# Expert stage seated in 11 blocks of 32 tokens, native fp32 products in four column tiles

**Profile.** The page is one execution under the profiler, slowest core; times in us unless marked ns, Lnnn a source line. Parts: engine busy times, 40 slices in busy tenths (PEclk is TensorE's granted clock), DMA queues, the critical chain, the costliest instruction groups (busy, mean ns, idle before and its releaser), DMA issues.

```text
span 2202.3 us, 31326 instructions
## 1 busy us (share of the span) xinstructions
PE 2074.1 (94%) x13208; PEld 1803.7 (82%) x13208; DVE 1342.5 (61%) x1294; ACT 1134.0 (51%) x1458; POOL 455.4 (21%) x308
## 2 busy tenths in 40 slices
PE   6999988999999999899999898999999988999997
PEld 5899977999899989799989676877777876877775
DVE  5766436566655565656663477566666457565665
ACT  4675445656466554456644345454454345554553
POOL 2584000377057400017631000000000100000000
PEclk9999999999999999699999998999999998999999
DMA  9887522697678656168857304688888405788875
GB/s 319 301 299 233 195 96 87 227 302 265 220 266 280 214 169 189 37 214 285 290 168 219 115 1 182 242 309 328 306 307 288 163 1 192 256 307 316 327 285 190
DMA packets 224348, 494.95 MB, mean 225 GB/s; under 512 B 10824, under 2 KB 167608, under 8 KB 199472
## 3 DMA queue, kind: packets, MB, share of 16 engines
q1 hardware_dynamic: 200608, 410.20, 54.3%
q0 software_dynamic: 23328, 81.71, 10.9%
q10 hardware_dynamic: 272, 1.05, 0.1%
HBM read 485.53 MB, written 12.10 MB: 226 GB/s over the span
## 4 chain that ended last, share of the span: by engine, by line
PE 85%; DVE 8%; ACT 3%; DMA 2%; issue 1%; PEldq 0%; DVEq 0%; PEld 0%; SPq 0%; ACTq 0%
PE psum L1022 82%; DVE nrm L2122 1%; DMA ring<-in_ffn_w_up 1%; DVE low L2122 1%; DMA ring<-in_ffn_w_gate 1%; PE psum L1629 1%; DVE nrm L2242 1%; DVE xl L2122 1%; DVE x L2445 1%; ACT wh L1719 1%; PE psum L1275 1%; PE psum L1091 1%; PEldq L685 0%; DVE nrm L2216 0%; DVE aux L2122 0%
## 5 line engine op out<-in xcount | busy, mean ns | idle before, releaser
L2122 DVE TENSOR_TENSOR low<-ring,wh 128x2048 fp32r<-128x2048 f32 (+2 forms) x338 | 819.6, 2440 | 501.6 <-ACT wh L1719 497.5
L1719 ACT ACTIVATE wh<-ring 128x2048 fp32r<-128x2048 f32 (+2 forms) x338 | 640.8, 1903 | 423.0 <-PE psum L1022 226.9
L1022 PE MATMUL psum<-xh,wh 128*128 128x256 f32 (+1 forms) x1848 | 521.5, 282 | 16.8 <-DVE xl L2122 9.9
L1022 PE MATMUL psum<-xl,wh 128*128 128x256 f32 (+1 forms) x1848 | 521.2, 282 | 0.0
L1022 PE MATMUL psum<-xh,low 128*128 128x256 f32 (+1 forms) x1848 | 519.3, 281 | 0.0
L1022 PEld LDWEIGHTS psum<-xh,wh 128*128 128x128 f32 (+1 forms) x1848 | 350.0, 189 | 23.6 <-issue 16.9
L787 POOL TENSOR_TENSOR big<-big 128x1024 f32<-128x1024 f32 x144 | 307.0, 2132 | 235.9 <-ACT big L1816 228.0
L1022 PEld LDWEIGHTS psum<-xl,wh 128*128 128x128 f32 (+1 forms) x1848 | 348.2, 188 | 1.9
L1022 PEld LDWEIGHTS psum<-xh,low 128*128 128x128 f32 (+1 forms) x1848 | 348.6, 189 | 0.4
L1022 PE MATMUL psum<-wh,xh 128*128 128x256 f32 (+4 forms) x816 | 260.1, 319 | 4.2 <-DVE xl L2122 4.0
L1022 PE MATMUL psum<-wh,xl 128*128 128x256 f32 (+4 forms) x816 | 259.6, 318 | 0.0
(11 more groups left out here) (350 smaller groups left out, 2293.3 us busy)
## 6 DMA issues: line engine op xcount, KB each, us to landing
ring<-in_moe_w_gate SPq DMA_DIRECT2D x64, 1024.0 KB, 5.7
ring<-in_moe_w_up SPq DMA_DIRECT2D x64, 1024.0 KB, 6.1
ring<-in_moe_w_down SPq DMA_DIRECT2D x64, 1024.0 KB, 5.7
big<-in_ada_w POOLq DMA_DIRECT2D x48, 1024.0 KB, 7.2
ring<-in_ffn_w_gate SPq DMA_DIRECT2D x44, 1024.0 KB, 6.0
ring<-in_ffn_w_up SPq DMA_DIRECT2D x44, 1024.0 KB, 5.8
ring<-in_ffn_w_down SPq DMA_DIRECT2D x44, 1024.0 KB, 5.3
ring<-in_mlstm_w_in SPq DMA_DIRECT2D x16, 1024.0 KB, 5.6
```

The source lines that it names most:

```text
L1022: return pe.matmul(out_, lhsT, rhs, start=start, stop=stop, **kw)
L1719: act.activation(wh[n % PARTS][:, 0:w], ring[SLOT_OF[n]][:, 0:w], ACT.Copy).then_inc(high, 1)
L2122: return dve.tensor_tensor(out_, a, b, op)
```

**Starting point.**

| quantity | before |
|---|---|
| time, median of 3 runs (range) | 2202.9 us (2196.07 to 2202.91) |
| profiled execution, its own time | 2204.07 us |
| its span | 2202.3 us |
| granted TensorE clock, mean | 0.967 |
| PE busy | 2074.1 us (94%) |
| VectorE (DVE) busy | 1342.5 us (61%) |
| ScalarE (ACT) busy | 1134.0 us (51%) |
| DMA moved | 494.95 MB, mean 225 GB/s |
| chain that ended last | PE 85%, DVE 8%, ACT 3%, DMA 2% |

**Task.**

```python
N_EXPERTS = 16
N_GROUPS = 4
EXPERTS_PER_GROUP = N_EXPERTS // N_GROUPS
TOP_K = 2
D_EXPERT = 512
...
def grouped_moe(h, router_w, router_b, w_gate, w_up, w_down):
    ...
    aff = jax.nn.sigmoid((xf @ router_w).astype(jnp.float32))
    biased = (aff + router_b.astype(jnp.float32)).reshape(T, N_GROUPS, EXPERTS_PER_GROUP)
    grp_score = jnp.sum(lax.top_k(biased, TOP_K)[0], axis=-1)
    g_sel = jnp.argmax(grp_score, axis=-1)
    local = lax.top_k(biased[tok, g_sel], TOP_K)[1]
    expert = g_sel[:, None] * EXPERTS_PER_GROUP + local
    w = aff[tok[:, None], expert]
    w = w / jnp.sum(w, axis=-1, keepdims=True)
    ...
    def expert_block(args):
        xb, e = args
        hid = jax.nn.silu(xb @ w_gate[e]) * (xb @ w_up[e])
        return hid @ w_down[e]
```

**Change tried.** Each group gets one block of 32 seats, and what does not fit goes to seven further blocks that are given to the groups at run time. The 11 blocks make three windows of 128, 128 and 96 seats. A window's blocks are multiplied in four column tiles (three in the last), each tile with its own group's weights as the moving operand, in native fp32. A step loads one half of one matrix for the same expert index of all four groups, 4 pieces in a fixed order; a layer has 24 steps. The first window reads the loaded pieces. For the seven further blocks the weights are copied on chip, by a group number read from memory, into fixed buffers: two halves a step, five copies a half by VectorE and two by ScalarE. No weights are split in this stage. Loads no longer wait for the router, and the stage uses eight slots. Not shown: the seat rows' copies, the turning and weighting of hidden rows by window, the return of outputs to token rows, and the extra constants.

```diff
-WINDOWS = 5
-SLOTS_ALL = WINDOWS * P
-BLOCKS = 20
-HALF = P // 2
+WINDOWS = 3
+TILE = 32
+COPIES = 7
+COPIES_DVE = 5
+SEATS = (4 + COPIES) * TILE
+STEPS = [(q, which, half) for q in range(4) for which in "gud" for half in range(2)]
...
+        assert ring_addr == big_addr - 4 * SLOT * RING
+        experts_raw = nc.alloc_sbuf_tensor_at("experts_raw", [P, 8 * SLOT], F32, offset=ring_addr)
+        seated = nc.alloc_sbuf_tensor_at("seated", [P, 3 * D], F32, offset=xh_addr)
+        onehot_all = nc.alloc_sbuf_tensor_at("onehot", [P, TT * W3], F32R, offset=xh_addr + 4 * 3 * D)
+        copied_at = ([wh_addr + 4 * D * i for i in range(4)] + [wide_addr + 4 * D * i for i in range(3)],
+                     [wide_addr + 4 * D * i for i in (3, 4, 5)] + [big_addr + 4 * D * i for i in (6, 7)]
+                     + [hh_addr, hh_addr + 4 * D])
+        copied = [[nc.alloc_sbuf_tensor_at(f"copied{b}_{d}", [P, D], F32, offset=at) for d, at in enumerate(row)]
+                  for b, row in enumerate(copied_at)]
...
         SLOT_OF, PREVIOUS, USES = [], [], []
         for kind, _, more in stream:
-            slots = RING + 1 if kind == "moe" else RING
-            for _ in range(6 * E if kind == "moe" else 3 * more if kind == "ffn" else 1):
-                last = [max((n for n, at in enumerate(SLOT_OF) if at == i), default=-1) for i in range(slots)]
-                i = last.index(min(last))
+            for m in range(6 * E if kind == "moe" else 3 * more if kind == "ffn" else 1):
+                last = [max((n for n, at in enumerate(SLOT_OF) if at == i), default=-1) for i in range(RING + 3)]
+                i = m % 8 if kind == "moe" else last.index(min(last[0:RING]))
                 PREVIOUS.append(last[i])
                 SLOT_OF.append(i)
                 USES.append(SLOT_OF.count(i))
...
             def load(n, src, shape):
                 if USES[n] > 1:
                     sp.wait_ge(piece_used, PREVIOUS[n] + 1)
+                    copies = copies_of(PREVIOUS[n])
+                    if copies:
+                        sp.wait_ge(copied_act, copies)
+                        sp.wait_ge(copied_dve, copies)
                 sp.dma_start(slot(n, shape), src).then_inc(loaded[SLOT_OF[n]], 16)
...
-                    sp.wait_ge(order_set, what + 1)
-                    group = []
-                    for m, which, q, half in moe_order():
-                        if q == len(group) < 4:
-                            group.append(sp.value_load(order[0:1, q:q + 1], min_val=0, max_val=3))
-                        load(n + m, moe_piece(which, what, half, group[q % 4] * 4 + q // 4),
+                    for m in range(6 * E):
+                        _, which, half = STEPS[m // 4]
+                        if m == 5:
+                            sp.wait_ge(turn_low, 4 * (TURNS[what] - 1))
+                        load(n + m, moe_piece(which, what, half, m % 4 * 4 + STEPS[m // 4][0]),
                              DN if which == "d" else GUM)
                     n += 6 * E
...
+        GATE_BANK, UP_BANK, DOWN_BANK, TURN_BANK = (0, 2, 4), (1, 3, 5), (0, 6, 4), (6, 7, 3)
+        GATHER_BANK = (2, 3, 4, 6, 7, 2, 3, 6)
+        seats_in = (P, P, SEATS - 2 * P)
+        seated_x = seated[:, 0:KT * SEATS].rearrange("p (k j) -> p k j", k=KT)
+        onehot = onehot_all[:, :].rearrange("p (t j) -> p t j", t=TT)
+        raw_pieces_of = experts_raw[:, :].rearrange("p (s g b n) -> p s g b n", s=2, g=4, b=2)
...
+        def window_done(eng, n0, k, S, r):
+
+            if r == 0:
+                eng.wait_ge(piece_used, n0 + 4 * S + 4)
+            elif r == 1:
+                eng.wait_ge(second_done, len(STEPS) // 2 * k + S // 2 + 1)
+            else:
+                eng.wait_ge(copies_used, 2 * len(STEPS) * k + 2 * S + 2)
...
-            def gather(k, part):
+            def gather(k):
+
+                pe.wait_ge(rows_low, 2 * k + 2)
+                pe.wait_ge(slots_set, 3 * k + 2)
+                for kt in range(KT):
+                    if kt == 5:
+                        pe.wait_ge(seated_dve, 4 * k + 1)
+                    elif kt == 6:
+                        pe.wait_ge(seated_act, 4 * k + 1)
+                    elif kt == 7:
+                        pe.wait_ge(seated_act, 4 * k + 2)
+                    for t in range(TT):
+                        for rows in (rows_h, rows_l):
+                            last = mm(psum[:, GATHER_BANK[kt], 0:SEATS], rows[:, t, kt * P:(kt + 1) * P],
+                                      onehot[:, t, 0:SEATS], t == 0 and rows is rows_h, t == TT - 1 and rows is rows_l)
                     last.then_inc(gathered, 1)
...
-                def gate_up(q):
...
-                                    if w < 4:
-                                        last = three(psum[:, banks[w == 1], :], window_x(w, kt),
-                                                     both(piece, slice(0, P), i, slice(0, FE)), kt == 0, kt == KT - 1)
-                                    else:
-                                        for c in range(2):
-                                            seats = slice(HALF * c, HALF * (c + 1))
-                                            last = mm(psum[seats, banks[0], 0:256], x4[:, kt, seats],
-                                                      slot(n, GUM)[:, i, :].rearrange("p (q h s) -> p h q s", h=2, s=2)
-                                                      [:, c], kt == 0, kt == KT - 1)
...
-                def down(q):
-                    for half in range(2):
-                        n = n0 + moe_index("d", q, half)
-                        if unsplit(q):
-                            piece_in(n)
-                        else:
-                            split_in(n)
-                        piece = parts(n, DN)
-                        for w in windows_of(q):
-                            if half == 0:
-                                pe.wait_ge(moe_low, b0 + block_of(q, w) + 1)
-                                if before(q, w) >= 0:
-                                    pe.wait_ge(moe_added, a0 + before(q, w) + 1)
-                            h = [a[w == 1][:, :, :].rearrange("p f t -> p (f t)") for a in (hh, hl)]
-                            for i in range(2):
-                                f = 2 * half + i
-                                if w == 4:
-                                    last = small_down(small_hidden, slot(n, DN), f, slice(0, 512), YA[0])
-                                    continue
-                                for side in range(2):
-                                    last = three(psum[:, YA[w == 1] + side, :],
-                                                 both(h, slice(0, P), slice(f * P, (f + 1) * P)),
-                                                 both(piece, slice(0, P), i, slice(side * 512, (side + 1) * 512)),
-                                                 f == 0, f == 3)
-                        last.then_inc(piece_used, 1)
-
...
+                def weights_at(S, r, tile, i):
+
+                    shape = DN if STEPS[S][1] == "d" else GUM
+                    if r == 0:
+                        return slot(n0 + 4 * S + tile, shape)[:, i, :]
+                    per = shape[0] // 2
+                    buffer = copied[i // per][4 * (r - 1) + tile]
+                    return buffer[:, :].rearrange("p (i n) -> p i n", i=per)[:, i % per, :]
+
+                def products(S, r, units):
+
+                    q, which, half = STEPS[S]
+                    for i in units:
+                        for tile in range(4 if r < 2 else 3):
+                            rows = slice(TILE * tile, TILE * (tile + 1))
+                            weights = weights_at(S, r, tile, i)
+                            if which == "d":
+                                f = 2 * half + i
+                                for side in range(2):
+                                    last = mm(psum[rows, DOWN_BANK[r] + side, :],
+                                              hidden_columns[r][:, f * P + TILE * tile:f * P + TILE * (tile + 1)],
+                                              weights[:, 512 * side:512 * (side + 1)], f == 0, f == 3)
                             else:
+                                kt, bank = KT // 2 * half + i, (GATE_BANK if which == "g" else UP_BANK)[r]
+                                seats = slice(P * r + TILE * tile, P * r + TILE * (tile + 1))
+                                last = mm(psum[rows, bank, :], seated_x[:, kt, seats], weights, kt == 0, kt == KT - 1)
                     return last
 
+                def ready(S, r):
+
+                    q, which, half = STEPS[S]
+                    if which == "g" and q == 0 and r == 0:
+                        pe.wait_ge(seated_act, 4 * k + 2 + 2 * half)
+                        pe.wait_ge(seated_dve, 4 * k + 2 + 2 * half)
+                    if half:
+                        return
+                    if which == "g" and q == 0 and r == 1:
```

(249 more changed lines are left out.)

345 lines of the change are left out of this document (88 added, 257 removed).

**Predicted.** It took TensorE to bound the expert stage before, with TensorE, loads and copies close together after. Per layer, 24 steps of 12 us (288) plus 12 seating and 8 return make 308, saving 40, 80 in all: 2120 us, range 2060 to 2200.

**Outcome.** The kernel now needs 6.5% less time.

The changed kernel takes 2057.1 us (median of 4 runs, 2055.3 to 2064.5) against 2202.9 us: a ratio of 0.9346 with a 95% interval of 0.9327 to 0.9365, so 145.8 us less. The forecast was 2120 us with a range of 2060 to 2200.

What follows compares the result with a forecast made beforehand.

Steps and rivals of the forecast that it cites:

- The dropped splitting: Expert stage: the change removes the splitting and two thirds of the matmul passes, with everything moved to native fp32.
- TensorE bounds the stage before: Expert stage before the change: TensorE busy without a gap, DMA engines at 328 GB/s and a share of 0.88.
- A set of four costs what a set of two did: Expert-stage matmuls: four column tiles run side by side as two do, so a set still takes 0.91 us.
- 10.9 us a step: TensorE's time for one expert-stage step: 12 sets, from two tiles together needing 0.91 us.
- 12 us a step: Expert-stage step with TensorE, loads and copies close together and copies waiting for buffers; 24 steps are 288 us.
- The 20 us for seating and return: Each layer's expert stage outside its 24 steps: 12 us for seating plus 8 us for the return.
- The loads' term: Four loads of an expert-stage step, 4.19 MB: 10.0 us at 421 GB/s, 12.8 us at 328.
- The copies' term: On-chip weight copies per step: VectorE's ten at most 1.2 us each, about 13 us with other work; ScalarE's four about 1 us each.
- The side case of the down steps: Down steps: if the queue keeps each tile's two products in order, those steps near 19 us, kernel about 2175 us.
- The strongest case against: Expert stage: only two tiles ever overlap, a set takes 1.82 us, kernel near 2595 us; slower overall had 0.17.

**Why the prediction had the direction right and the size wrong.**

- **The main cause.** In the expert stage four products of 32 tokens, each with its own expert's weights, run side by side in four column tiles of TensorE: 32 entries of the trace (two a product) took 3.64 us, where 16 entries in two tiles had taken 3.65 us before. So all groups share three windows of seats, where there were four full ones and a half one, and TensorE needs 65.0 us for four experts in place of 80.2. The stage is 69.1 us shorter in the first layer and 66.0 in the second, 135 of the 146 us. With at most two products side by side in three quarters of the steps the kernel took 2423.9 us, slower than the 2202.9 us of before. With one tile fewer in each set it took 2057.2 us, the same as the full change (2057.1), and the same 34.53 us of TensorE held 211 entries in place of 291.
- **The dropped splitting is not the gain.** The forecast counted two thirds of the matmul passes as removed. But three passes for 128 seats had taken 0.70 us, and a set of four native fp32 tiles takes 0.85 us. What pays is fewer windows.
- **TensorE bounds the stage before: right.** It was busy without a gap for 80.2 us per four experts, and what replaced that, 65.0 us per four, is again nearly all TensorE's (busy 217.3 of 220 us).
- **A set of four costs what a set of two did: right; 10.9 us a step: right partly by luck.** The forecast took 12 sets of 0.91 us. That price holds the tail of a group of four sets; back to back a set takes 0.85 us, so 12 take 10.2 us. Transposes of hidden rows and waits, which the forecast's 10.9 did not hold, bring the measured step to 65.0 / 6 = 10.84 us. The Trainium skill's page "TensorE: Matmul & The Clock Gate", in "Part 3: Packing small matmuls — row/col tiling", gives 2.38 times the speed for three column tiles of 32; the entries here show four side by side at no loss beyond the tail.
- **12 us a step: the step that failed.** The forecast laid 1.1 us on TensorE's own 10.9, since its estimates for loads (10.0 to 12.8 us) and VectorE (up to 13 us) lay so close and each copy waits for its buffer. They overlapped instead: a step took 10.84 us. 24 steps of 1.16 us are 28 us a layer, 56 us in all, of the 63 us by which the time was missed. The 20 us for seating and return fit: from the cast of the group order to the last product the second stage took 280.3 us, 20 us more than 24 steps.
- **The loads' term.** The forecast's upper bound, 12.8 us a step, read the 328 GB/s of before as if it could be a limit, but there the slots came free at TensorE's pace. With eight slots the loads ran at 394 GB/s and a share of 0.97 in a stretch of 50 us, 10.6 us a step: just under TensorE. They are the next limit, together with the copies that must leave a slot before it is loaded again: without the third window's products in three quarters of the steps the kernel took 2052.8 us, 4.2 us less, and moved 384 GB/s.
- **The copies' term.** The forecast's bound of 1.2 us a copy on VectorE came from a copy out of PSUM. The copy within on-chip memory took 0.69 us on average and 0.61 back to back. The Trainium skill's page "VectorE: DVE Perf Modes", in "Mode 2×_2P — use both read ports for one tensor", says that a one-source fp32 operation from and to SBUF runs at twice the rate, and the trace agrees (0.61 us against 1.22). With the copies cut to an eighth the kernel took 2049.6 us, 7.4 us less.
- **The side case of the down steps (2175 us): did not happen.** In a down step a tile gets two products in a row, and the forecast priced such a step at 19 us if the queue keeps that order. The 32 entries of four such sets took 3.68 us, as in the gate step. The sum of the side case was off too: eight down steps a layer at 7 us more each are 112 us over both layers, so about 2232 us.
- **The strongest case against (2595 us if only two tiles ever overlap): did not happen.** All four tiles of a set ran together: 16 products took 3.64 us, and the same entries took twice as long (6.98 us in place of 3.56) once only two tiles were used.
- **The loads that no longer wait for the router** are worth 9.1 us: with that wait put back the kernel took 2066.1 us.
- **The rest.** The profiled execution was 12 us earlier even before the first expert stage, where the work is unchanged. The stretch between the two stages took the same (117.4 us before, 117.7 after). The scratch tile's new place does not explain the 12 us (ratio 1.0002 with that alone); their cause stays open.

**What to carry to other kernels.**

Count windows as well as passes: here a product became dearer (0.85 us against 0.70) and the stage still shorter, as tiles with weights of their own let small groups share a window. When the estimates of two resources lie close together, do not add a margin for both: where loads and copies are buffered the slower one nearly alone sets the pace. Here the waits for copies cost TensorE about 0.2 us of a step of 10.84 us (65.0 us a period against 63.9 with the copies cut short). Before a load rate goes into a sum as a limit, ask whether the slots or the DMA engines held it: the DMA share beside it (0.88, then 0.97) and a short burst (421 GB/s in the kernel before) tell. Price a copy by a row with the same source memory, or carry half of the PSUM price as the other bound.

**What the runs showed that was not expected.**

In a down step the program issues two products for the first tile, then two for the second, and so on. The windows view of the kernel after at the start of the second window, with the instructions on `hidden_columns` alone (columns: length, PE, PEld, ACT, clock, DMA share, GB/s; counts in brackets are entries under way), shows four at once from the beginning:

```profile
1400.06:1400.11 0.05, 0.05 (x4) 0.05 (x8) 0.00 (x0) 1.00 1.35 328
...
1400.41:1400.46 0.05, 0.05 (x4) 0.00 (x0) 0.05 (x1) 1.00 0.00 0
...
1400.51:1400.56 0.05, 0.05 (x8) 0.05 (x4) 0.05 (x1) 1.00 0.39 164
```

Four start together and four more 0.45 us later. The trace does not name an entry's tile, but the time does: if each product waited for the earlier ones to start, the second product of a tile would hold up the next tile's first, and the 16 products of a window would need an estimated nine turns of 0.85 us, 7.7 us; they took 3.68 us in the first window. So a product for a free tile does not wait behind an earlier one for a busy tile. The Trainium skill's page "TensorE: Matmul & The Clock Gate", in "Part 3: Packing small matmuls — row/col tiling", has matmuls start and end strictly in program order; here the measurement differs, and it decides.
